# Value projections computed token-major, the levels of the recurrence spread between their matmuls, and query and key statistics inside the last projection tile

**Profiler page.** How to read it: one execution, slowest core, us unless ns; L and a number is a source line. 1 busy time by engine, 2 the same in 40 slices (tenths; PEclk the granted TensorE clock), 3 DMA queues, 4 the chain that set the end, 5 groups by cost and what they waited for, 6 DMA issues and landing times.

```text
span 1005.8 us, 18390 instructions
## 1 busy us (share of the span) xinstructions
PE 983.5 (98%) x7187; PEld 915.0 (91%) x7187; DVE 560.2 (56%) x1041; ACT 434.9 (43%) x668; POOL 484.4 (48%) x337
## 2 busy tenths in 40 slices
PE   4999999999999999999999999999999999999998
PEld 3999999999788889999988899999999999888886
DVE  7507358964365652322325898777777777913002
ACT  4243264442676664222241455555555556611110
POOL 1475831222342322323243467888888887433231
PEclk9999999999999999999999999999999999999999
DMA  9977222213001114665672122233222231322231
GB/s 340 309 87 102 63 63 64 62 46 84 12 23 42 43 43 154 218 226 163 212 248 87 42 84 75 84 90 91 85 84 85 84 96 53 126 72 75 88 126 58
DMA packets 132066, 105.38 MB, mean 105 GB/s; under 512 B 6902, under 2 KB 112283, under 8 KB 131739
## 3 DMA queue, kind: packets, MB, share of 16 engines
q1 hardware_dynamic: 127112, 97.32, 32.5%
q0 software_dynamic: 1568, 3.15, 2.1%
q10 hardware_dynamic: 3315, 3.94, 1.1%
HBM read 99.91 MB, written 3.42 MB: 103 GB/s over the span
## 4 chain that ended last, share of the span: by engine, by line
PE 91%; DVE 3%; issue 2%; SPq 1%; POOL 1%; DMA 1%; ACT 1%; DVEq 0%; POOLq 0%; ACTq 0%
PE PJ L724 11%; PE PJ L729 10%; PE PJ L725 10%; PE PA L1246 6%; PE PA L1247 6%; PE PA L1248 6%; PE PA L1139 4%; PE PA L1140 4%; PE PA L1141 4%; PE PJ L1139 3%; PE PJ L1141 3%; PE PJ L1140 3%; PE PA L1048 2%; PE PJ L1031 2%; PE PA L862 2%
## 5 line engine op out<-in xcount | busy, mean ns | idle before, releaser
L554 POOL TENSOR_TENSOR wlo<-wraw,whi 128x1024 fp32r<-128x1024 f32 x66 | 165.8, 2513 | 340.4 <-ACT whi L1299 251.7
L724 PE MATMUL PJ<-h_hi,whi 128*128 128x320 f32 x640 | 196.4, 315 | 0.4 <-ACT qk_rs L1454 0.4
L725 PE MATMUL PJ<-h_lo,whi 128*128 128x320 f32 x640 | 192.7, 309 | 0.0
L729 PE MATMUL PJ<-h_hi,wlo 128*128 128x320 f32 x640 | 145.8, 309 | 0.0
L724 PEld LDWEIGHTS PJ<-h_hi,whi 128*128 128x128 f32 x640 | 120.2, 188 | 3.1 <-issue 1.4
L725 PEld LDWEIGHTS PJ<-h_lo,whi 128*128 128x128 f32 x640 | 120.3, 188 | 0.0
L1299 ACT ACTIVATE whi<-wraw 128x1024 fp32r<-128x1024 f32 x51 | 53.7, 1053 | 143.9 <-PE PJ L729 79.1
L729 PEld LDWEIGHTS PJ<-h_hi,wlo 128*128 128x128 f32 x640 | 107.0, 188 | 0.0
L1690 ACT ACTIVATE whi<-wraw 128x1024 fp32r<-128x1024 f32 x21 | 22.3, 1061 | 98.7 <-PE PA L1141 51.6
L681 POOL TENSOR_TENSOR behind<-behind_val,behind 128x512 fp32r<-128x512 f32 x40 | 52.1, 1301 | 19.0 <-ACT behind L1669 19.0
L1248 PE MATMUL PA<-h_hi,behind 128*128 128x320 f32 x192 | 59.3, 309 | 0.0
(11 more groups left out here) (439 smaller groups left out, 2774.7 us busy)
## 6 DMA issues: line engine op xcount, KB each, us to landing
wraw<-in_w_in_dram SPq DMA_DIRECT2D x82, 256.0 KB, 3.1
ada_rest<-in_w_ada_dram SPq DMA_DIRECT2D x32, 512.0 KB, 5.1
wraw<-in_w_up_dram SPq DMA_DIRECT2D x48, 256.0 KB, 3.5
wraw<-in_w_down_dram SPq DMA_DIRECT2D x42, 256.0 KB, 3.1
raw_even<-in_w_up_dram SPq DMA_DIRECT2D x40, 256.0 KB, 3.6
ada<-in_w_ada_dram SPq DMA_DIRECT2D x8, 1024.0 KB, 9.6
out_dram<-x ACTq DMA_DIRECT2D x10, 256.0 KB, 2.5
x_rows<-in_x_sample_dram SPq DMA_DIRECT2D x2, 1024.0 KB, 7.0
```

The costliest lines, as they stand in the source:

```text
L554: pool.tensor_tensor(wlo[:, slot, 0:k, :], wraw[:, slot, 0:k, :], whi[:, slot, 0:k, :].bitcast(F32), ALU.subtract).then_inc(lo_done, 1)
L724: pe.matmul(out, whi[:, slot, w0 + k, :], hi(k)[:, tok], start=start and k == k0, stop=False)
L725: pe.matmul(out, whi[:, slot, w0 + k, :], lo(k)[:, tok], start=False, stop=False)
L729: mm = pe.matmul(out, wlo[:, slot, w0 + k, :], hi(k)[:, tok], start=False, stop=stop and k == k1 - 1)
```

**Old kernel.**

| | before |
|---|---|
| median of three runs | 1007.43 us |
| the profiled execution: time, span | 1007.67 us, 1005.8 us |
| TensorE matmul busy, share of the span | 983.5 us, 98% |
| VectorE, ScalarE, GpSimd busy | 56%, 43%, 48% |
| share of the chain that ended last: PE | 91% |
| TensorE idle in 242 to 272 us / 272 to 290 us of the span | 1.51 us / 0.54 us |
| TensorE idle in 85 to 242 us and in 290 to 384 us | 0 us |
| granted clock in all of these stretches | 1.00 |
| high part of a weight tile (ScalarE L1299), low part (GpSimd L554), mean of one | 1.05 us, 2.51 us |
| weight DMA of 256 KB, median from issue to landing | 3.1 us |
| one level of the recurrence (L862, two pieces of the chain) | 1.99 + 0.45 us |
| start of one level to the start of the next | 9.66 us |

**Computes.**

```python
def block(x, cond, lp, ctx=None):
    h = rmsnorm(x, g_mix) * (1 + sc1) + sh1
    gq, gk, gv, gr, zf, zb, nq, nk, nv, m_gla, m_na = split_in(h @ w_in)
    # widths: gq, gk 256; gv, gr 512; zf, zb 16; nq, nk, nv 512; m_gla, m_na 1024
    ...
    o_gla, s_f, s_b = gla_bidir(q, k, v, la_f, la_b, s0_f, s0_b)
    b_gla = (rmsnorm(o_gla, g_gla).reshape(B, T, GLA_V) * jax.nn.silu(gr)) @ w_gla_o
    qn = rmsnorm(nq.reshape(B, T, NA_HEADS, NA_HD), g_qn)
    kn = rmsnorm(nk.reshape(B, T, NA_HEADS, NA_HD), g_kn)
    vn = nv.reshape(B, T, NA_HEADS, NA_HD)
    o_na = na_latent_attention(qn, kn, vn, k_ctx, v_ctx, rpb)   # latent tokens
    ...
    x = x + gt1 * mix
    x = x + gt2 * conv_ffn(h2, w_up, w_conv, b_conv, w_down)
```

**Patch.** Both value projections become token-major: the activations are the stationary operand and 512 weight columns the moving one, in four chunks of 256 rows of the model width (two times 128), five tiles of 128 tokens and three matmuls per product, 120 matmuls of 512 columns for each branch. The two groups of transposes are gone. The GLA values come after the sixth GLA tile, the attention values right behind them, then ten "fill" tiles (two of the output gate, four keys and four queries in turn). The levels are cut into their three groups of token tiles: levels 0 to 2 go between the matmuls of the attention values, levels 3 to 7 between blocks of the fill tiles. The statistics of the first three query and key pairs go into the last fill tile, after its blocks 0, 3 and 6; those of the fourth stay in the attention's first step. The attention values are now brought into the grouped token order by DMA: 1 MB is written to a DRAM scratch and read back by eight DMAs, all in the queue that also loads the weights; the straddling groups are copied by six DMAs within the chip's memory. The order in which ScalarE, GpSimd and VectorE do their shares, some PSUM banks and some buffer addresses change with it.

```diff
-C_NA = C_GLA + 12
-C_MG = C_NA + 12
+C_VALUES = C_GLA + 6
+N_VALUES = 8
+C_FILL = C_VALUES + N_VALUES
+N_FILL = 10
+C_MG = C_FILL + N_FILL
...
+GV_BANK = [("PA", 0), ("PA", 1), ("PA", 2), ("PA", 3), ("PJ", 2)]
+NV_BANK = [("PJ", 0), ("PJ", 1), ("PJ", 3), ("PJ", 2), ("PA", 2)]
+VALUE_LEVELS = {at: (n, g) for n, first in enumerate((12, 51, 90)) for g, at in enumerate((first, first + 9, first + 18))}
+LEVEL_BLOCK = {n: 6 + 10 * (n - 3) for n in range(3, 8)}
+KEY_BLOCK, STATE_BLOCK, OUT_BLOCK = 55, 60, 66
+STATS_BLOCK = [72, 75, 78]
... the DMA queue of the weights
+            for q in range(4):
+                value_chunk(C_VALUES + q, q, 512)
+            for q in range(4):
+                value_chunk(C_VALUES + 4 + q, q, IN_NA + 1024)
+            for n in range(C_FILL, C_FILL + 2):
+                chunk(n % 2, 0, w_in_v, (n - C_FILL) * P + 1280, n - 1)
+            sp.wait_ge(nvt_cp, NT)
+            sp.dma_start(value_dram.rearrange("(t p) n -> p t n", p=P), nv_rows[:, :, :]).then_inc(between_in, 16)
+            sp.wait_ge(between_in, 16)
+            for r in range(ROWS):
+                sp.dma_start(nv_tok[r:r + ROWS * (GC - 1) + 1:ROWS, 0:4, :],
+                             value_dram[r * GRID_W:(r + 1) * GRID_W].rearrange("(g c) n -> c g n", g=4)).then_inc(between_in, 16)
             with sp.Fori(0, 4) as i:
+                chunk(1, 0, w_in_v, i * P + (IN_NA + 512), i * 2 + C_FILL + 1)
+                chunk(0, 0, w_in_v, i * P + IN_NA, i * 2 + C_FILL + 2)
... TensorE
-            def v_rows():
...
-                for t in range(NT):
...
-                    for f in range(4):
-                        tr = pe.transpose(level_bank(t % 4)[:, f * P:(f + 1) * P], U[:, 4 + f, t * P:(t + 1) * P], ident[:, :])
-                    tr.then_inc(vt_ps, 1)
+            def token_major(out, act_hi_, act_lo_, k, t, w_hi, w_lo, start, stop):
+
+                tok = slice(t * P, (t + 1) * P)
+                pe.matmul(out, act_hi_[:, k, tok], w_hi, start=start, stop=False)
+                pe.matmul(out, act_hi_[:, k, tok], w_lo, start=False, stop=False)
+                return pe.matmul(out, act_lo_[:, k, tok], w_hi, start=False, stop=stop)
+
+            def value_tiles(first, bank, freed, tile_ps, between):
+
+                done = 0
+                for q in range(4):
+                    n = first + q
+                    pe.wait_ge(lo_done, n + 1)
+                    w_hi, w_lo = wide(whi[:, n % 2, :, :]), wide(wlo[:, n % 2, :, :])
+                    for t in range(NT):
+                        if q == 0:
+                            freed(t)
+                        for k in range(2):
+                            mm = token_major(psum(*bank[t]), h_hi, h_lo, 2 * q + k, t, w_hi[:, k, :], w_lo[:, k, :],
+                                             q == 0 and k == 0, q == 3 and k == 1)
...
+                            done += 3
+                            if done in between:
+                                level(*between[done])
...
+            value_tiles(C_VALUES, GV_BANK, gla_bank_free, vt_ps, {})
+            value_tiles(C_VALUES + 4, NV_BANK, nv_bank_free, vt_ps, VALUE_LEVELS)
...
-            for a in range(11):
-                attention_tile(a)
-                if a == 0:
-                    v_rows()
-                elif a <= N_LEVEL:
-                    level(a - 1)
-                elif a == 10:
-                    key_rows()
+            def fill(b0, b1):
+
+                for b in range(b0, b1):
+                    i, k = b // NK, b % NK
+                    n = C_FILL + i
+                    if k == 0:
+                        if i < 2:
+                            pe.wait_ge(nvt_cp, 2 * i + 2)
+                        else:
+                            pe.wait_ge(tile_freed, tiles_to(n - 2))
+                    project(n % 2, n + 1 if k == 0 else None, hh, hl, PJ, i % 2, k0=k, k1=k + 1, start=k == 0,
+                            stop=k == NK - 1, done=tile_ready if k == NK - 1 else None)
+
+            at_block = 0
+            for n in range(3, N_LEVEL):
+                fill(at_block, LEVEL_BLOCK[n])
+                level(n, 0)
+                level(n, 1)
+                at_block = LEVEL_BLOCK[n] + 2
+                fill(at_block - 2, at_block)
+                level(n, 2)
+            fill(at_block, KEY_BLOCK)
+            key_rows()
+            fill(KEY_BLOCK, STATE_BLOCK)
...
-            def values_turned(n):
-
-                for f in range(4):
-                    tr = pe.transpose(value_bank(n)[:, f * P:(f + 1) * P], nvraw[:, f, NV_TILES[n]:NV_TILES[n] + P], ident[:, :])
-                tr.then_inc(nvt_ps, 1)
...
+            at_block = OUT_BLOCK
             for n in range(3):
+                fill(at_block, STATS_BLOCK[n])
+                at_block = STATS_BLOCK[n]
                 qk_stats(n)
+            fill(at_block, N_FILL * NK)
...
+            scores(0)
+            gate_part(0)
+            qk_stats(3)
+            scores(1)
+            gate_part(1)
+            pe.wait_ge(sq_ln, 4)
+            probabilities(0)
+            gla_stats(0)
+            values(0)
... ScalarE
+            def fill_copy(i):
+
+                n = C_FILL + i
+                act.wait_ge(tile_ready, tiles_to(n))
...
+                    if i == 2:
+                        act.wait_ge(between_in, 16)
...
+            def fill_hi(i):
+
+                n = C_FILL + i
+                hi(n % 2, (n + 2) // 2 + 1)
+
+            for i in range(N_FILL - 2):
+                fill_copy(i)
+                fill_hi(i)
+                if 1 <= i < 5:
+                    level_exp(i + 5)
```

More of the change, by code:

```diff
@@ L48, with tiles_to @@
 N_DOWN = NF
+def tiles_to(n):
+    return n + 1 if n < C_VALUES else n + 1 - N_VALUES
 def in_order(cycle, cycles, first=1):
@@ L157, in hybrid_dit_step @@
         nqk = at("nqk", R + 25600, [8, TOK])
-        nv_tok = at("nv_tok", R + 46080, [NT, NH * HD])
-        nv_between = [at(f"nv_between{n}", R + o, [NH * HD]) for n, o in enumerate((3072, 64512, 132192))]
+        nv_tok = at("nv_tok", R + 128096, [NT, NH * HD])
+        nv_rows = at("nv_rows", R + 25600, [NT - 1, NH * HD])
+        nv_between = [at(f"nv_between{n}", R + o, [NH * HD]) for n, o in enumerate((3072, 64512, 138336))]
         v_tok = at("v_tok", R + 56320, [NT, GH * DV])
@@ L185, in hybrid_dit_step @@
         sc = at("sc", R + 56320, [2, 2, NEAR + PAST])
-        pT = at("pT", R + 128096, [2, NEAR + PAST])
-        bias = at("bias", R + 134240, [2, 3 * NEAR])
+        pT = at("pT", R + 46080, [2, NEAR + PAST])
+        bias = at("bias", R + 50176, [2, 3 * NEAR])
         ona = at("ona", R + 140384, [TOK])
@@ L301, in level_of, with level_bank @@
             return (lvl[:, 0], lvl[:, 1], lvl2[:, :, :])[(n + 1) % 3]
-        def level_bank(j):
-            return PA[:, j * BANK:(j + 1) * BANK] if j < 4 else PJ[:, (j - 2) * BANK:(j - 1) * BANK]
+        def level_bank(n, g, r):
+            pair = 0 if n < 3 else g % 2
+            return psum("PA", 2 * pair + r)
         def key_bank(j):
[L309 to L317, removed]
+            return psum("PA", j % 4)
         def value_rows(n):
@@ L364, in hybrid_dit_step @@
             "og_sqd", "og_st", "og_ln", "og_rsd", "og_n", "og_g", "og_hid", "og_lod"))
-        nvt_ps, nvt_cp, nv_stored = sem("nvt_ps"), sem("nvt_cp"), sem("nv_stored")
+        nvt_cp, nv_stored = sem("nvt_cp"), sem("nv_stored")
+        values_ps, between_in = sem("values_ps"), sem("between_in")
         bias_set, sqq_set, sqk_set, sq_ps, sq_ln, sq_rs, nqk_set, ko_ps, ko_cp, ko_stored = (sem(n) for n in (
@@ L441, in _, with value_chunk @@
                              by_column[r * GC:(r + 1) * GC]).then_inc(mask_in, 16)
-            with sp.Fori(0, 4) as i:
[L443 to L448, removed]
+            def value_chunk(n, q, col):
+                sp.wait_ge(lo_done, n - 1)
+                for k in range(2):
+                    sp.dma_start(wide(wraw[:, n % 2, :, :])[:, k, :], w_in_v[:, 2 * q + k, col:col + 512]).then_inc(raw_in[n % 2], 16)
@@ new lines, in _ @@
+            chunk(0, 0, w_in_v, 3 * P, 3)
+            for n in (5, 6):
+                chunk(n % 2, 0, w_in_v, n * P + 384, n - 1)
+            for q in range(4):
[6 more added lines that the diff above has]
+            sp.dma_start(value_dram.rearrange("(t p) n -> p t n", p=P), nv_rows[:, :, :]).then_inc(between_in, 16)
@@ new lines, in _ @@
+            sp.wait_ge(between_in, 16)
+            for r in range(ROWS):
+                sp.dma_start(nv_tok[r:r + ROWS * (GC - 1) + 1:ROWS, 0:4, :],
+                             value_dram[r * GRID_W:(r + 1) * GRID_W].rearrange("(g c) n -> c g n", g=4)).then_inc(between_in, 16)
+            with sp.Fori(0, 4) as i:
+                chunk(1, 0, w_in_v, i * P + (IN_NA + 512), i * 2 + C_FILL + 1)
+                chunk(0, 0, w_in_v, i * P + IN_NA, i * 2 + C_FILL + 2)
+            for n in range(4):
+                chunk((n + 1) % 2, 0, w_in_v, n * P + IN_MGLA, C_MG + n - 1)
```

(234 more changed lines are left out.)

32 lines of the change are left out of this document (5 added, 27 removed).

**Estimate beforehand.** TensorE was taken to bound this stage, with almost no idle time and a full clock. Terms: -6 (transposes) - 3 (products) - 1 (idle time) + 2 (seams) + 2 (stall) = -6 us, so 1001.4 us, range 997 to 1006.

**Effect.** The edit hardly moved the run time (+0.23%).

The changed kernel takes 1010.40 us (median of 15 runs), the kernel before 1007.96 us in the runs beside it: a ratio of 1.0023, 95% interval 1.0015 to 1.0031. It is 2.4 us slower. One of the 15 runs took 1381.81 us at a mean granted clock of 0.658; the ratio leaves it out. Its profiled execution took 1010.59 us with a span of 1008.5 us.

The account below looks back on a forecast made before the run.

Parts of the forecast that it names:

- the count of new waits: Waits put before TensorE: about 2 us of stall from the trip through DRAM, none for VectorE at the levels.
- trip through DRAM: Attention values written and read back in the weight queue: third fill tile's weights about 19 us after values, 2 us stall.
- Transposes: Value transposes removed from TensorE: 2.18 + 2.77 + 1.09 = 6.04 us less.
- Token-major products: Value matmuls of one branch go from about 28.7 us to 27.2 us; two branches give back about 3 us.
- Idle time around the statistics: TensorE's idle time there shrinks by about 1 us, as the statistics' logarithms run under the last tile.
- Seams: Eleven more level pieces and three statistics between blocks: an estimated 0.1 to 0.2 us each, some 2 us added.
- I expect no wait: VectorE's work per level keeps its size while a level has about 11 us instead of 9.66 us: no wait.
- the strongest way to the other side: Write, reads and weights collide; third fill tile's weights 10 us late or more, levels' copies behind: about 1010 us; slower 0.10.

**Why the prediction was wrong.**

It forecast 1001.4 us, 6 us less than before; the kernel took 1010.4 us, 2.4 us more, outside the range.

The main cause of the measured outcome is the attention's start, which grew by 4.7 us. The change moves the end of the last projection tile right up to the first scores; before, it had ended 22.7 us ahead of them. GpSimd makes the bias tables for the first softmax behind the low part of a weight tile (the rest that the high part leaves), which has to wait until this tile is done, so VectorE's first maxima came late, TensorE stood idle for 2.42 us, and the granted clock fell to a mean of 0.64 in the next 4.5 us. With the tables alone moved ahead of that low part the wait and the lower clock were gone and the kernel took 1006.4 us, 4.0 us less and 0.17% below the kernel before. The gate matmuls start 0.27 us apart after the wait and 0.15 us apart without it. The Trainium skill, "TensorE: Matmul & The Clock Gate", Part 1, says that TensorE's clock is throttled by default and that activity releases it. The trace agrees with it: the granted clock was 0.50 from 273 to 275.5 us, behind the wait, and 1.00 again from 276 us, after TensorE had worked without a pause.

The step that failed is the count of new waits. The prediction looked for them in the trip through DRAM and at the levels, and at the attention's start it only saw a gain: it followed ScalarE's logarithms under the last tile and put at nothing what GpSimd still had to do between that tile and the first softmax. In its place the runs showed a wait of 2.42 us and 1.4 us of gate matmuls at the lower clock. A second step is mis-sized: the cuts cost some 5 us and not 2 (2.1 us in the levels, some 3.2 us in the first matmuls behind the pieces). With the tables moved ahead the kernel was still 5 us above the forecast.

Point by point:

- Transposes, 6.04 us off: held. They are gone and were 6.0 us of TensorE's time.
- Token-major products, 3 us off: over half. The new rate is as forecast (0.228 us, 27.3 us a branch). The old products were over-sized: the rate was taken from six blocks that include a slow start (0.149 us), while a long run of tiles goes at 0.147 us. The gain is 1.8 us.
- Idle time around the statistics, 1 us off: the recurrence's output and the first three statistics did shrink by 2.0 us, but the sum stopped there, and the 4.7 us behind them stand against it.
- Seams (cuts of a level into pieces with projection matmuls between), 0.1 to 0.2 us each and 2 us in all: mis-sized; no row stood behind this price. A cut costs 0.39 us: 15 more cuts in levels 3 to 7 made the kernel 5.7 us slower. At that price the eleven more pieces of the levels come to some 4.3 us (an estimate: no run left them uncut), and the three statistics between blocks add to it.
- "I expect no wait" for VectorE at the levels: failed, by 1.5 us. The mean time per level was enough, but in levels 0 to 2 TensorE now needs each group of a level copied at once. With the tables moved ahead and levels 1 and 2 nine matmuls later the wait only moved on to level 2 and the time stayed (1006.51 us, 1006.39 us with the tables alone). Each of the two waits (1.49 and 1.60 us) follows a VectorE instruction that took 2.1 to 2.2 us longer beside a low part that GpSimd was making; that this is their cause is not shown.
- The trip through DRAM, 2 us of stall and the strongest way to the other side: no stall at all. Its rows after, of the DMA queue, GpSimd and TensorE:

```profile
153.85 0.37 SPq L466 DMA_DIRECT2D value_dram<-nv_rows  x1
158.05 5.53 SPq L469 DMA_DIRECT2D nv_tok<-value_dram  x8
163.96 0.41 SPq L415 DMA_DIRECT2D wraw<-in_w_in_dram  x1
```

```profile
168.98 2.75 POOL L590 TENSOR_TENSOR wlo<-wraw,whi 128x1024 fp32r<-128x1024 f32 x1 [11.47 <-ACT whi L1363]
```

```profile
170.20 2.06 PE L935 MATMUL PA<-lvl 64*128 64x128 f32 x32
172.19 0.41 PE L767 MATMUL PJ<-h_hi,whi 128*128 128x320 f32 x1
```

The write took 4.2 us, not 7, the eight reads 5.5 us of issuing, not 4; the weights' low part was done at 171.73 us, 18.7 us after the values ended at 153.02 us (19 were forecast). The two tiles and the level before it took TensorE until 170.20 us, 17.2 us (17 were forecast), but two groups of the next level stand there too, which the forecast had left out, so that TensorE came to this tile only at 172.19 us. It is close: 0.5 us of room.

In sum: of the forecast 10 us of gain about 9.8 us came, though split otherwise; against it stand some 5 us of cuts, 1.5 us of waiting at the levels and 4.7 us at the attention's start.

**What to carry to other kernels.**

When work is moved under the last tile of a stage, list for every engine what its program still holds between that tile and the first result of the next stage; an engine that was comfortably early before (here GpSimd, whose low part lay 20 us ahead of the scores) becomes the last one, and its order may have to change with the move. Count the seams when small matmuls are spread between large ones, and take their price from a trace, from the piece itself and the first matmul behind it together (0.15 and 0.19 us more here). A mean rate per stage does not show a handover that must come at once.

**What the runs showed of the hardware.**

- A cut between the levels' 64-row matmuls and the 128-row projection matmuls costs 0.39 us of TensorE time without any idle time in the profile. The Trainium skill, "TensorEngine Tiling (Array Packing)", Key Properties, says that a change of the tiling mode drains TensorE; the cost at these changes fits it. But the matmuls behind the statistics, which use all 128 rows, also begin slowly (18 of them in 2.88 us, where the long-run rate gives 2.64 us), so the runs do not show that the mode is the whole reason.
- 2.42 us without a matmul, in a stage that had been dense, were followed by a stretch at the lower clock, which cost 1.4 us more in the 12 gate matmuls. The kernel with 15 more cuts kept the wait of 2.42 us, and there too the clock fell (0.59 from 278 to 280 us); in both kernels without the wait it stayed at 1.00. It need not come every time: one of the 15 runs of the changed kernel had a mean granted clock of 1.000 and took 1008.46 us.
- A VectorE product of 128x2560 took 4.90 us while GpSimd made a low part that had begun 0.18 us earlier (124.49 to 126.88 us), and 2.82 us one level later without one. In the kernel before, where such a product began 0.18 us ahead of the low part (142.09 and 142.27 us), the product took 2.82 us and the low part 4.87 us instead of 2.4 us: in these places the one that began later took some 2 us longer.
